# Memory cross attention by halves of the tokens, beside the query products and the output products

## Chip, cores and metric

The kernel runs on one core of a Trainium2 chip. The metric is the time of one execution on the device, in microseconds (us). Before the change it is 3581.82 us, the median of 3 runs (3581.07 to 3585.02).

## What is computed

Two transformer blocks for one sequence of 256 tokens and a width of 2048, in fp32. The change touches one sub-layer of the second block, the attention of the tokens to a memory of 256 rows with 4 heads of 128:

```python
def memory_cross_attention(h, mem_n, w_q, w_kv, w_o):
    B, S, _ = h.shape
    q = (h @ w_q).reshape(B, S, N_MEM_HEADS, HEAD_DIM)
    kv = (mem_n @ w_kv).reshape(B, -1, 2, N_MEM_HEADS, HEAD_DIM)
    k, v = kv[:, :, 0], kv[:, :, 1]
    s = jnp.einsum('bshd,bmhd->bhsm', q, k).astype(jnp.float32) * HEAD_DIM ** -0.5
    p = jax.nn.softmax(s, axis=-1).astype(v.dtype)
    o = jnp.einsum('bhsm,bmhd->bshd', p, v).reshape(B, S, MEM_WIDTH)
    return o @ w_o

# within a layer of second_block
        x = x + memory_cross_attention(rms_norm_2(x, g_cross[l]), rms_norm_2(mem, g_mem[l]),
                                       w_cq[l], w_ckv[l], w_co[l])
        x = x + conv_glu_ffn(rms_norm_2(x, g_ffn[l]), w_up[l], conv_w[l], conv_b[l], w_down[l])
```

The keys and values of the memory are made earlier, ahead of the self attention of the block.

## The kernel before

**Tiling.** The 256 tokens are two halves of 128 (`tt` = 0 and 1). PSUM has eight banks of 128x512. Banks 0 to 3 form two pairs (`pairs[0]` is banks 0 and 1, one for each token half, `pairs[1]` is banks 2 and 3); banks 4 to 7 serve transposes, scores and the like. Weights are read as a stream of slots of 128x2048 (four blocks of 128 input rows and 512 output columns). SyncE's queue loads slot n into one of two raw buffers once the low part of slot n-2 is made (`lo_ready`). ScalarE makes the high part of a slot in a reduced-mantissa fp32 form (`split_high`, L682), VectorE the low part as the difference (`split_low`, L690). There are four places for high and low parts, so slot n's high part waits until slot n-4 has been used (`slots_used`). A product of 128x128 by 128x512 is three matmuls: high by high, high by low, low by high (L723 to L725, and L779 to L781 with a transposed attention output, `YH` and `YL`, as left operand).

**Slots.** 435 to 438 hold the query weights (`CROSS_SLOT` is 435), 439 to 442 the output weights, from 443 on those of the feed-forward layer. Splits run three slots ahead (`LEAD`).

**Order.** Each engine has one queue, written out by hand, and waits on semaphores. `first_products` multiplies the normalised rows, which it transposes group by group, with the four query slots; in the last slot, block by block, it does token half 0 and then half 1. `cross_tensor`, `cross_scalar` and `cross_vector` then do the attention, each step for both token halves before the next: ScalarE evacuates the queries (L828) behind the high parts of slots 439, 440 and 441; TensorE transposes them (L3007), VectorE copies them (L3066); TensorE makes scores (L3014), VectorE maxima (L3070) and their scaling (L3073), ScalarE exponentials with their sums (L3050), head by head; TensorE transposes the weights (L3021), VectorE copies them (L3076), TensorE multiplies with the values (L3029), VectorE scales (L3081), TensorE transposes the result (L3036), ScalarE makes its high part `YH` (L3056), VectorE the low part `YL` (L3088). Scores, weights and values are fp32; one such matmul shows as two instructions. Then `last_products` makes the output products: token half 0 into banks 0 to 3, one output slot after the other, then token half 1 likewise. `last_out` on VectorE adds each bank to the residual and takes its statistics (`add_half`, L808 and L812), then normalises the half's rows for the feed-forward layer. `last_splits` and `turn_high` are ScalarE's side. GpSimd takes powers for the norms and makes the low parts of slots 443 and 444 once rows are normalised.

Of the kernel before, what the change touches and what calls it, by code (L numbers as in the profile page):

```python
# [24 lines left out]
P = 128  # L25
T = 256
# [314 lines left out]
def program(nc, a, keep):  # L341
# [303 lines left out]
    kT_ready = sem("kT_ready")  # L645
    cq_nat = sem("cq_nat")
# [63 lines left out]
    def products(pe, n, chunks, width, pair, first, last, xh=XH, xl=XL, k0=0, cols=None, done=True, only=None,  # L710
# [15 lines left out]
        if done:  # L726
            ins.then_inc(slots_used, 1)

# [55 lines left out]
    def first_products(pe, claims, n, width, pair, i, source):  # L784
# [13 lines left out]
        products(pe, n.plus(3), 4, width, pair, False, True, k0=12)  # L798
# [100 lines left out]
    def last_out(dve, slot, i, norm, begun=False):  # L899
# [3 lines left out]
        for c in range(4):  # L903
            add_half(dve, slot, 0, c)
# [2093 lines left out]
    CROSS_BANKS = (6, 7, 4, 5)  # L2998
    HEADS = range(MEM_HEADS)

    def cross_tensor(pe, claims):
        first_products(pe, claims, At(CROSS_SLOT), N, 0, 6, src)
        pe.wait_ge(kT_ready, 1)
        pe.wait_ge(cq_nat, 1)
        for h in HEADS:
            for tt in range(TT):
                ins = nc.tensor.transpose(bank[4 + h // 2][:, (h % 2) * T + tt * P:(h % 2) * T + tt * P + P],  # L3007
                                          nat[:, 0, tt, h * P:h * P + P], ident)
        ins.then_inc(cqT_done, 1)
        qT = nat[:, 1, :, :].rearrange("p t (h n) -> p (t h) n", n=T)  # L3010
        pe.wait_ge(cqT_ready, 1)
        for h in HEADS:
            for tt in range(TT):
                ins = nc.tensor.matmul(bank[CROSS_BANKS[h]][:, tt * T:tt * T + T], qT[:, h, tt * P:tt * P + P],  # L3014
                                       memk[:, h, :], start=True, stop=True)
            ins.then_inc(cs_done, 1)
        for h in HEADS:
            pe.wait_ge(cprob_ready, h + 1)
            for kc in range(TT):
                for tt in range(TT):  # L3020
                    ins = nc.tensor.transpose(bank[CROSS_BANKS[h]][:, kc * T + tt * P:kc * T + tt * P + P],  # L3021
                                              cprob[:, h, tt, kc * P:kc * P + P], ident)
            ins.then_inc(cpT_done, 1)
        wait(pe, free[1], claims.claim(1))
        for h in HEADS:
            pe.wait_ge(cpT_ready, h + 1)
            for tt in range(TT):
# [4 lines left out]
        ins.then_inc(cpv_done, 1)  # L3032
        pe.wait_ge(co_nat, 1)
        for h in HEADS:
            for tt in range(TT):
                ins = nc.tensor.transpose(bank[4 + h // 2][:, (h % 2) * T + tt * P:(h % 2) * T + tt * P + P],  # L3036
                                          nat[:, 0, tt, h * P:h * P + P], ident)
        ins.then_inc(coT_done, 1)
        pe.wait_ge(col_ready, 1)
        last_products(pe, claims, CROSS_SLOT + 4, 7, src)  # L3040

    def cross_scalar(act):
        for s in range(4):
            split_high(act, At(CROSS_SLOT + s + LEAD))
        evacuate(act, nat[:, 0, :, :], 0, At(CROSS_SLOT + 3))
        act.drain().then_inc(cq_nat, 1)
        for h in HEADS:
            act.wait_ge(cmax_ready, h + 1)
            for tt in range(TT):
                ins = nc.scalar.activation(cprob[:, h, tt, :], bank[CROSS_BANKS[h]][:, tt * T:tt * T + T], ACT.Exp,  # L3050
                                           scale=SCALE["flat"], bias=cmax[:, h, tt:tt + 1],
                                           accum_out=csum[:, h, tt:tt + 1])
            act.drain().then_inc(cprob_ready, 1)
        act.wait_ge(coT_done, 1)
        for b in range(2):
            nc.scalar.activation(YH[:, 2 * b:2 * b + 2, :].rearrange("p h t -> p (h t)"), bank[4 + b][:, :], ACT.Copy)  # L3056
        act.drain().then_inc(coh_ready, 1)
        last_splits(act, CROSS_SLOT + 4, 7)

    def cross_vector(dve):  # L3060
        for s in range(4):
            split_low(dve, At(CROSS_SLOT + s + LEAD))
        dve.wait_ge(cqT_done, 1)
        qT = nat[:, 1, :, :].rearrange("p t (h n) -> p (t h n)", n=T)
        for b in range(2):
            ins = nc.vector.tensor_copy(qT[:, b * N:b * N + N], bank[4 + b][:, :])  # L3066
        dve.drain().then_inc(cqT_ready, 1)
        for h in HEADS:
            dve.wait_ge(cs_done, h + 1)
            nc.vector.tensor_reduce(cmax[:, h, :], bank[CROSS_BANKS[h]][:, :].rearrange("p (t k) -> p t k", t=TT),  # L3070
                                    axis=AX.X, op=ALU.max, negate=True)
            dve.drain()
            nc.vector.tensor_scalar(cmax[:, h, :], cmax[:, h, :], SCALE["flat"], None, ALU.mult).then_inc(cmax_ready, 1)  # L3073
        for h in HEADS:
            dve.wait_ge(cpT_done, h + 1)
            nc.vector.tensor_copy(cprobT[:, h, :], bank[CROSS_BANKS[h]][:, :]).then_inc(cpT_ready, 1)  # L3076
        nc.vector.reciprocal(csum[:, :, :], csum[:, :, :])
        dve.drain()
        dve.wait_ge(cpv_done, 1)
        for tt in range(TT):  # L3080
            ins = nc.vector.tensor_tensor(nat[:, 0, tt, :].rearrange("p (h n) -> p h n", n=P),  # L3081
                                          pairs[1][tt][:, :].rearrange("p (h n) -> p h n", n=P),
                                          csum[:, :, tt:tt + 1].to_broadcast([P, MEM_HEADS, P]), ALU.mult)
        ins.then_inc(free[1], 1)
        dve.drain().then_inc(co_nat, 1)
        dve.wait_ge(coh_ready, 1)
        for b in range(2):
            nc.vector.tensor_tensor(YL[:, 2 * b:2 * b + 2, :].rearrange("p h t -> p (h t)"), bank[4 + b][:, :],  # L3088
                                    YH[:, 2 * b:2 * b + 2, :].bitcast(F32).rearrange("p h t -> p (h t)"), ALU.subtract)
        dve.drain().then_inc(col_ready, 1)  # L3090
        last_out(dve, CROSS_SLOT + 4, 7, rms_norm(8, acc, src))


# [299 lines left out]
```

## Time and profile before

| | |
|---|---|
| median of 3 runs | 3581.82 us (3581.07 to 3585.02) |
| profiled execution, its own time | 3577.95 us |
| span of its instructions | 3576.3 us |
| mean granted TensorE clock | 0.979 |
| TensorE busy | 3392.8 us, 95% |
| VectorE busy | 2403.4 us, 67% |
| ScalarE busy | 1541.6 us, 43% |
| GpSimd busy | 232.0 us, 6% |

All durations are of the one profiled execution; its times count from the first instruction of the span. A granted clock of 1.00 is 2.4 GHz, one of 0.50 is 1.2 GHz. A row of a timeline joins equal instructions that follow each other: for several its duration is from the first's start to the last's end. Instructions of one engine can overlap, so that a matmul of 0.39 us can follow another after 0.23 us. In brackets stands how long the engine had been idle and what released it; "DVEq" or "ACTq" is a drain or semaphore step of that engine's queue.

### The profile page before, as it was taken

The numbers are of one execution on the slowest core, as the hardware profiler recorded it, in microseconds if no ns is written. First come the engines' busy times: TensorE is split into PE (matmuls) and PEld (weight loads), VectorE is DVE, ScalarE is ACT, GpSimd is POOL, SyncE is SP. The second block draws the span as 40 slices with busy tenths as digits, with TensorE's granted clock in tenths as the row PEclk, the third lists the DMA queues.
The fourth block names the chain that finished last, engine by engine and source line by source line (L and its number), as shares of the span: only waits on it lengthen the run. The fifth ranks groups of instructions, "written<-read, shape, count | busy, mean of one in ns | idle before, by whom it ended". The sixth has DMA issues, their size and how long they took to land.

```text
span 3576.3 us, 48700 instructions
## 1 busy us (share of the span) xinstructions
PE 3392.8 (95%) x18186; PEld 2915.8 (82%) x18186; DVE 2403.4 (67%) x3128; ACT 1541.6 (43%) x1873; POOL 232.0 (6%) x256
## 2 busy tenths in 40 slices
PE   7899999989999998998899999999997999999998
PEld 6688888867888877886899898888996788888886
DVE  5677777775555566666899967766566666656555
ACT  3344444434444444443576653333443343443442
POOL 0000000010000013001332200000001100000000
PEclk9899999989999999999899999999999999999999
DMA  6455555545444444443332356656675355555553
GB/s 222 165 201 204 205 200 199 200 144 197 174 176 176 178 173 151 142 163 106 142 107 107 108 194 219 219 215 225 249 246 186 140 193 185 188 188 177 194 182 127
DMA packets 89366, 640.82 MB, mean 179 GB/s; under 512 B 10256, under 2 KB 10336, under 8 KB 12320
## 3 DMA queue, kind: packets, MB, share of 16 engines
q1 hardware_dynamic: 83376, 605.07, 46.9%
q0 software_dynamic: 5872, 34.13, 2.8%
q8 instruction: 80, 1.31, 0.1%
q14 instruction: 38, 0.31, 0.0%
HBM read 635.93 MB, written 3.23 MB: 179 GB/s over the span
## 4 chain that ended last, share of the span: by engine, by line
PE 61%; issue 16%; DVE 13%; DVEq 4%; DMA 3%; ACT 2%; POOL 1%; ACTq 0%; POOLq 0%; SPq 0%
PE banks L723 16%; PE banks L725 16%; PE banks L724 16%; DVE WL L690 4%; DMA raw<-in_stream 3%; DVE xc L1322 1%; ACT WH L682 1%; PE banks L740 1%; PE banks L741 1%; PE banks L742 1%; PE banks L1475 1%; PE banks L779 1%; DVEq L2534 1%; PE banks L781 1%; PE banks L780 1%
## 5 line engine op out<-in xcount | busy, mean ns | idle before, releaser
L690 DVE TENSOR_TENSOR WL<-raw,WH 128x2048 fp32r<-128x2048 f32 (+2 forms) x565 | 1191.9, 2112 | 672.9 <-ACT WH L682 659.6
L682 ACT ACTIVATE WH<-raw 128x2048 fp32r<-128x2048 f32 (+2 forms) x575 | 1019.5, 1775 | 1114.8 <-DMA raw<-in_stream 641.6
L723 PE MATMUL banks<-WH,XH 128*128 128x512 f32 (+2 forms) x2784 | 1059.8, 381 | 38.0 <-POOL WL L706 9.7
L725 PE MATMUL banks<-WH,XL 128*128 128x512 f32 (+2 forms) x2784 | 1036.3, 372 | 0.0
L724 PE MATMUL banks<-WL,XH 128*128 128x512 f32 (+2 forms) x2784 | 1035.2, 372 | 0.0
L723 PEld LDWEIGHTS banks<-WH,XH 128*128 128x128 f32 x2784 | 528.5, 190 | 126.7 <-issue 35.0
L725 PEld LDWEIGHTS banks<-WH,XL 128*128 128x128 f32 x2784 | 527.6, 190 | 81.2
L724 PEld LDWEIGHTS banks<-WL,XH 128*128 128x128 f32 x2784 | 528.7, 190 | 78.1 <-issue 1.7
L723 PE MATMUL banks<-WH,YH 128*128 128x512 f32 x976 | 392.7, 402 | 12.2 <-DVE acc L821 9.4
L724 PE MATMUL banks<-WL,YH 128*128 128x512 f32 x976 | 386.4, 396 | 0.0
L725 PE MATMUL banks<-WH,YL 128*128 128x512 f32 x976 | 385.5, 395 | 0.0
L723 PEld LDWEIGHTS banks<-WH,YH 128*128 128x128 f32 x976 | 183.3, 188 | 63.3 <-issue 15.8
L740 PE MATMUL banks<-XH,WH 128*128 128x256 f32 x768 | 225.8, 294 | 1.0 <-DVE XL L881 1.0
L741 PE MATMUL banks<-XH,WL 128*128 128x256 f32 x768 | 220.2, 287 | 0.0
L742 PE MATMUL banks<-XL,WH 128*128 128x256 f32 x768 | 219.8, 286 | 0.0
L725 PEld LDWEIGHTS banks<-WH,YL 128*128 128x128 f32 x976 | 183.2, 188 | 44.1
L724 PEld LDWEIGHTS banks<-WL,YH 128*128 128x128 f32 x976 | 183.4, 188 | 43.3 <-issue 1.7
L821 DVE TENSOR_TENSOR acc<-acc,banks 128x512 f32<-128x512 f32 x272 | 173.3, 680 | 34.9 <-PE banks L725 34.5
L980 POOL TENSOR_TENSOR powout<-powin,con 128x1 f32<-128x1 f32 (+2 forms) x33 | 28.7, 871 | 2049.8 <-DVE powin L967 1152.1
L740 PEld LDWEIGHTS banks<-XH,WH 128*128 128x128 f32 x768 | 150.6, 196 | 6.6 <-issue 5.1
L741 PEld LDWEIGHTS banks<-XH,WL 128*128 128x128 f32 x768 | 150.8, 196 | 0.0
L742 PEld LDWEIGHTS banks<-XL,WH 128*128 128x128 f32 x768 | 150.2, 196 | 0.0
(421 smaller groups left out, 3569.6 us busy)
## 6 DMA issues: line engine op xcount, KB each, us to landing
raw<-in_stream SPq DMA_DIRECT2D x571, 1024.0 KB, 4.8
gain<-in_gains POOLq DMA_DIRECT2D x9, 1024.0 KB, 5.3
arow<-acs_scratch POOLq DMA_DIRECT2D x8, 1024.0 KB, 5.1
offs<-in_ln_b POOLq DMA_DIRECT2D x4, 1024.0 KB, 9.0
acc<-in_x SPq DMA_DIRECT2D x2, 1024.0 KB, 7.3
raw<-in_stream SPq DMA_DIRECT2D x4, 512.0 KB, 6.0
toep<-rvec_scratch POOLq DMA_DIRECT2D x4, 512.0 KB, 7.6
out_y<-src SPq DMA_DIRECT2D x2, 1024.0 KB, 3.9
```

The costliest lines, as they stand in the source:

```text
L682: nc.scalar.activation(WH[:, n.first % PARTS, at], raw[:, n.first % RAWS, at], ACT.Copy).then_inc(hi_ready, 1)
L690: nc.vector.tensor_tensor(WL[:, n.first % PARTS, at], raw[:, n.first % RAWS, at], WH[:, n.first % PARTS, at].bitcast(F32), ALU.subtract).t ...
L723: nc.tensor.matmul(out, xh[:, k0 + k, at], wh[:, k, lo:hi], start=start, stop=False)
L724: nc.tensor.matmul(out, xh[:, k0 + k, at], wl[:, k, lo:hi], start=False, stop=False)
L725: ins = nc.tensor.matmul(out, xl[:, k0 + k, at], wh[:, k, lo:hi], start=False, stop=stop)
L740: nc.tensor.matmul(out, wh[:, k, at], XH[:, 4 * s + k, :], start=start, stop=False)
L741: nc.tensor.matmul(out, wl[:, k, at], XH[:, 4 * s + k, :], start=False, stop=False)
L742: ins = nc.tensor.matmul(out, wh[:, k, at], XL[:, 4 * s + k, :], start=False, stop=stop)
L779: nc.tensor.matmul(out, YH[:, k, at], wh[:, k, :], start=k == 0, stop=False)
L780: nc.tensor.matmul(out, YH[:, k, at], wl[:, k, :], start=False, stop=False)
L781: ins = nc.tensor.matmul(out, YL[:, k, at], wh[:, k, :], start=False, stop=k == chunks - 1)
L821: ins = nc.vector.tensor_tensor(at, at, pairs[pair][tt][:, :], ALU.add)
```

## The change

The attention runs by token halves, and the two halves' chains are shifted against each other and against the dense products on both sides:

- In the last query slot, TensorE does all of token half 0 first and signals it (`cq_half`). Half 1 follows in two parts, and the transposes of half 0's queries stand between them.
- Banks are assigned by token half: 4 and 5 to half 0, 6 and 7 to half 1. A bank of scores holds two heads of one token half, and is reused for the transposed weights; the values go to one bank of the half's own, no longer to pair 1.
- TensorE's order between the products is: scores of half 0, query transposes of half 1, weight transposes of half 0, scores of half 1, values of half 0, head transposes of half 0, weight transposes of half 1. Then the output products of token half 0 start. The values of half 1 come after the first output slot, the head transposes of half 1 after the second; the wait for half 1's low part comes ahead of token half 1's products.
- ScalarE evacuates each half for itself; the high parts of slots 441 and 442 move behind the high part of half 0's result. VectorE likewise: the low part of slot 441 comes after the weight copies of half 1, that of 442 within the half-sums, as do the scaling and the low part of half 1.
- Maxima and exponentials are for two heads of one half at a time; a weights copy of 128x512 becomes two of 128x256 with a strided target. Several drains ahead of a signal become a signal on the instruction itself.

The arithmetic is the same. The diff, cut to its core:

```diff
-    def last_products(pe, claims, slot, i, source, chunks=4, begun=(0, 0, 0, 0)):
+    def last_products(pe, claims, slot, i, source, chunks=4, begun=(0, 0, 0, 0), beside=None):
 
         for tt in range(TT):
             for c in range(4):
+                if beside is not None:
+                    beside(tt, c)
                 if c % 2 == 0 and (tt or not begun[c]):
...
+        def values_of(tt):
+
+            pe.wait_ge(cpT_ready, 2 * tt + 2)
+            for h in HEADS:
                 for kc in range(TT):
-                    ins = nc.tensor.matmul(pairs[1][tt][:, h * P:h * P + P],
+                    ins = nc.tensor.matmul(value_bank(tt)[:, h * P:h * P + P],
                                            cprobT[:, h, kc * T + tt * P:kc * T + tt * P + P],
                                            memv[:, kc, h * P:h * P + P], start=kc == 0, stop=kc == 1)
...
+        def second_half(tt, c):
+
+            if (tt, c) == (0, 1):
+                values_of(1)
+            if (tt, c) == (0, 2):
+                turn_heads(1)
+            if (tt, c) == (1, 0):
+                pe.wait_ge(col_ready, 2)
+
+        n = At(CROSS_SLOT)
+        first_products(pe, claims, n, N, 0, 6, src, ends=False)
+        products(pe, n.plus(3), 4, N, 0, False, True, k0=12, tts=(0,), done=False).then_inc(cq_half, 1)
+        products(pe, n.plus(3), 4, N, 0, False, True, k0=12, tts=(1,), done=False, only=(0, 1))
+        turn_query(0)
+        products(pe, n.plus(3), 4, N, 0, False, True, k0=12, tts=(1,), only=(2, 3))
+        pe.wait_ge(kT_ready, 1)
+        for b in range(2):
+            scores_of(0, b)
+        turn_query(1)
+        for b in range(2):
+            turn_weights(0, b)
+        for b in range(2):
+            scores_of(1, b)
+        values_of(0)
+        turn_heads(0)
+        for b in range(2):
+            turn_weights(1, b)
         pe.wait_ge(col_ready, 1)
-        last_products(pe, claims, CROSS_SLOT + 4, 7, src)
+        last_products(pe, claims, CROSS_SLOT + 4, 7, src, beside=second_half)
 
     def cross_scalar(act):
-        for s in range(4):
+        for s in range(3):
             split_high(act, At(CROSS_SLOT + s + LEAD))
-        evacuate(act, nat[:, 0, :, :], 0, At(CROSS_SLOT + 3))
+        act.wait_ge(cq_half, 1)
+        nc.scalar.activation(nat[:, 0, 0, :], bank[0][:, :], ACT.Copy)
         act.drain().then_inc(cq_nat, 1)
-        for h in HEADS:
-            act.wait_ge(cmax_ready, h + 1)
...
+        act.wait_ge(slots_used, CROSS_SLOT + 4)
+        nc.scalar.activation(nat[:, 0, 1, :], bank[1][:, :], ACT.Copy).then_inc(free[0], 1)
+        act.drain().then_inc(cq_nat, 1)
+        for tt in range(TT):
+            for b in range(2):
+                act.wait_ge(cmax_ready, 2 * tt + b + 1)
+                for x in range(2):
+                    h = 2 * b + x
+                    nc.scalar.activation(cprob[:, h, tt, :], score_bank(tt, b)[:, x * T:x * T + T], ACT.Exp,
+                                         scale=SCALE["flat"], bias=cmax[:, h, tt:tt + 1], accum_out=csum[:, h, tt:tt + 1])
+                act.drain().then_inc(cprob_ready, 1)
         act.wait_ge(coT_done, 1)
+        nc.scalar.activation(YH[:, :, 0:P], column_bank(0).rearrange("p (h t) -> p h t", h=4), ACT.Copy).then_inc(coh_ready, 1)
+        split_high(act, At(CROSS_SLOT + 3 + LEAD))
+        split_high(act, At(CROSS_SLOT + 4 + LEAD))
+        act.wait_ge(coT_done, 2)
+        nc.scalar.activation(YH[:, :, P:T], column_bank(1).rearrange("p (h t) -> p h t", h=4), ACT.Copy).then_inc(coh_ready, 1)
+        last_splits(act, CROSS_SLOT + 4, 7, True)
+
+    def cross_vector(dve):
...
+        def second_half(c):
+
+            if c == 1:
+                scaled(1)
+                split_low(dve, At(CROSS_SLOT + 4 + LEAD))
+            if c == 2:
+                low_columns(1)
+
+        for s in range(3):
+            split_low(dve, At(CROSS_SLOT + s + LEAD))
+        query_columns(0)
         for b in range(2):
...
+            maxima(0, b)
+        query_columns(1)
         for b in range(2):
...
+            weight_columns(0, b)
+        nc.vector.reciprocal(csum[:, :, 0:1], csum[:, :, 0:1])
         dve.drain()
...
         for b in range(2):
...
+            maxima(1, b)
+        scaled(0)
+        low_columns(0)
+        for b in range(2):
+            weight_columns(1, b)
+        nc.vector.reciprocal(csum[:, :, 1:2], csum[:, :, 1:2])
+        dve.drain()
+        split_low(dve, At(CROSS_SLOT + 3 + LEAD))
+        last_out(dve, CROSS_SLOT + 4, 7, rms_norm(8, acc, src), True, beside=second_half)
```

## Rows read from the trace of the kernel before

**Rows 1.** The page: busy time of the engines, share of the span, instructions.
```profile
PE 3392.8 (95%) x18186; PEld 2915.8 (82%) x18186; DVE 2403.4 (67%) x3128; ACT 1541.6 (43%) x1873; POOL 232.0 (6%) x256
```

**Rows 2.** Windows: stretch, length, busy PE, PEld, DVE, ACT, POOL, clock, DMA share, GB/s.
```profile
2749.00:2756.70 7.70, 7.70 (x35) 6.21 (x34) 4.40 (x2) 3.84 (x2) 0.00 (x0) 1.00 0.41 134
2756.70:2784.00 27.30, 15.44 (x82) 12.72 (x81) 12.28 (x21) 9.43 (x22) 0.00 (x0) 0.81 0.27 107
2784.00:2809.00 25.00, 25.00 (x106) 20.11 (x107) 16.03 (x22) 5.35 (x5) 5.58 (x4) 0.93 0.14 46
```

**Rows 3.** Chain of waits, 2749 to 2785: start, us, what.
```profile
2754.47 4.64 DMA raw<-in_stream
...
2764.17 0.69 DVE nat L3066
2764.86 0.64 DVEq L3067
...
2775.26 3.59 PE banks L3029 x32
```

**Rows 4.** Timeline of TensorE's matmuls, 2751 to 2784: start, us, line, idle before.
```profile
2751.32 0.39 PE L723 MATMUL banks<-WH,XH 128*128 128x512 f32 x1
...
2756.53 0.39 PE L725 MATMUL banks<-WH,XL 128*128 128x512 f32 x1
2762.19 1.94 PE L3007 MATMUL banks<-con,nat 128*128 128x128 f32 x8 [5.27 <-ACTq L3046]
2765.54 6.32 PE L3014 MATMUL banks<-memk,nat 128*128 128x256 f32 x16 [1.41 <-DVEq L3067]
...
2773.48 0.66 PE L3021 MATMUL banks<-con,toep 128*128 128x128 f32 x4 [0.74 <-ACTq L3053]
...
2780.26 1.09 PE L3036 MATMUL banks<-con,nat 128*128 128x128 f32 x8 [1.43 <-DVEq L3085]
2783.90 0.50 PE L779 MATMUL banks<-WH,YH 128*128 128x512 f32 x1 [2.55 <-DVEq L3090]
```

**Rows 5.** Timeline of ScalarE, 2752 to 2800.
```profile
2752.64 1.92 ACT L682 ACTIVATE WH<-raw 128x2048 fp32r<-128x2048 f32 x1 [0.67 <-DMA raw<-in_stream]
2759.13 1.91 ACT L682 ACTIVATE WH<-raw 128x2048 fp32r<-128x2048 f32 x1 [4.57 <-DMA raw<-in_stream]
2760.95 1.07 ACT L828 ACTIVATE nat<-banks 128x512 f32<-128x512 f32 x2
...
2768.62 0.47 ACT L3050 ACTIVATE toep<-banks,cmax 128x256 f32<-128x256 f32 x1 [6.61 <-DVE cmax L3073]
...
2769.45 0.20 ACT L3050 ACTIVATION_READ_ACCUMULATOR toep<-banks,cmax 128x1 f32 x1
...
2799.82 1.92 ACT L682 ACTIVATE WH<-raw 128x2048 fp32r<-128x2048 f32 x1 [15.28 <-PE banks L781]
```

**Rows 6.** Windows of the three stretches at the lower clock, 2729 to 2788.
```profile
2729.87:2733.28 3.41, 3.41 (x10) 2.67 (x9) 3.09 (x6) 0.00 (x0) 3.41 (x2) 0.50 0.74 255
2760.60:2770.80 10.20, 7.20 (x20) 5.78 (x21) 5.30 (x7) 2.90 (x10) 0.00 (x0) 0.50 0.34 127
2784.47:2787.88 3.41, 3.41 (x10) 2.64 (x9) 2.29 (x1) 0.07 (x1) 0.00 (x0) 0.50 0.00 0
```

**Rows 7.** Timeline of VectorE, 2754 to 2798.
```profile
2754.60 2.29 DVE L690 TENSOR_TENSOR WL<-raw,WH 128x2048 fp32r<-128x2048 f32 x1 [0.29 <-ACT WH L682]
...
2768.42 0.17 DVE L3073 TENSOR_SCALAR cmax<-cmax 128x2 f32<-128x2 f32 x1
...
2796.96 0.69 DVE L808 TENSOR_TENSOR acc<-acc,banks 128x512 f32<-128x512 f32 x1 [1.34 <-PE banks L781]
2797.74 0.69 DVE L812 BATCH_NORM_STATS2 stats<-acc 128x6 f32<-128x512 f32 x1
```

**Rows 8.** Groups by line and shape, VectorE, 2600 to 2720: busy us, mean ns.
```profile
L1594 DVE COPY probT<-banks 128x384 f32<-128x384 f32 x5 | 2.7, 537 | 0.0
L1630 DVE SCALAR_TENSOR_TENSOR YL<-banks,YH 128x256 fp32r<-128x256 f32 x6 | 2.5, 420 | 2.2 <-ACT YH L1530 2.2
```

More of the change, by code:

```diff
@@ L645, in program @@
     kT_ready = sem("kT_ready")
+    cq_half = sem("cq_half")
     cq_nat = sem("cq_nat")
@@ L782, in half_products, with first_products @@
         return ins
-    def first_products(pe, claims, n, width, pair, i, source):
+    def first_products(pe, claims, n, width, pair, i, source, ends=True):
         wait(pe, free[pair], claims.claim(pair))
@@ L797, in first_products @@
         pe.wait_ge(xl_ready, 8 * i + 8)
-        products(pe, n.plus(3), 4, width, pair, False, True, k0=12)
+        if ends:
+            products(pe, n.plus(3), 4, width, pair, False, True, k0=12)
     def add_half(dve, slot, tt, c):
@@ L897, in statistics, with last_out @@
             nc.vector.bn_stats(stats[:, tt, c, :], source[:, tt, c * N:c * N + N])
-    def last_out(dve, slot, i, norm, begun=False):
+    def last_out(dve, slot, i, norm, begun=False, beside=None):
         if not begun:
@@ L903, in last_out @@
         for c in range(4):
+            if beside is not None:
+                beside(c)
             add_half(dve, slot, 0, c)
@@ new lines, in score_bank, with column_bank, value_bank, turn_query @@
+    def score_bank(tt, b):
+        return bank[4 + 2 * tt + 1 - b]
+    def column_bank(tt):
+        return bank[4 + 2 * tt]
+    def value_bank(tt):
+        return bank[4 + 2 * tt + 1]
+    def cross_tensor(pe, claims):
+        qT = nat[:, 1, :, :].rearrange("p t (h n) -> p (t h) n", n=T)
+        def turn_query(tt):
+            pe.wait_ge(cq_nat, tt + 1)
+            for h in HEADS:
+                ins = nc.tensor.transpose(column_bank(tt)[:, h * P:h * P + P], nat[:, 0, tt, h * P:h * P + P], ident)
+            ins.then_inc(cqT_done, 1)
+        def scores_of(tt, b):
+            pe.wait_ge(cqT_ready, tt + 1)
+            for x in range(2):
+                h = 2 * b + x
+                ins = nc.tensor.matmul(score_bank(tt, b)[:, x * T:x * T + T], qT[:, h, tt * P:tt * P + P], memk[:, h, :],
+                                       start=True, stop=True)
+            ins.then_inc(cs_done, 1)
+        def turn_weights(tt, b):
+            pe.wait_ge(cprob_ready, 2 * tt + b + 1)
+            for x in range(2):
+                for kc in range(TT):
+                    ins = nc.tensor.transpose(score_bank(tt, b)[:, x * T + kc * P:x * T + kc * P + P],
+                                              cprob[:, 2 * b + x, tt, kc * P:kc * P + P], ident)
@@ L3023, in cross_tensor @@
             ins.then_inc(cpT_done, 1)
[L3024 to L3027, printed above, removed]
+        def values_of(tt):
+            pe.wait_ge(cpT_ready, 2 * tt + 2)
+            for h in HEADS:
                 for kc in range(TT):
-                    ins = nc.tensor.matmul(pairs[1][tt][:, h * P:h * P + P],
+                    ins = nc.tensor.matmul(value_bank(tt)[:, h * P:h * P + P],
                                            cprobT[:, h, kc * T + tt * P:kc * T + tt * P + P],
@@ L3031, in cross_tensor, with turn_heads @@
                                            memv[:, kc, h * P:h * P + P], start=kc == 0, stop=kc == 1)
[L3032 to L3038, printed above, removed]
+            ins.then_inc(cpv_done, 1)
+        def turn_heads(tt):
+            pe.wait_ge(co_nat, tt + 1)
+            for h in HEADS:
+                ins = nc.tensor.transpose(column_bank(tt)[:, h * P:h * P + P], nat[:, 0, tt, h * P:h * P + P], ident)
+            ins.then_inc(coT_done, 1)
@@ L3054, in cross_scalar @@
-        act.wait_ge(coT_done, 1)
-        for b in range(2):
[L3056 to L3064, printed above, removed]
-        for b in range(2):
[L3066 to L3077, printed above, removed]
-        dve.drain()
[L3079 to L3086, printed above, removed]
-        for b in range(2):
[L3088 to L3091, printed above, removed]
@@ new lines, in cross_scalar @@
+        act.wait_ge(slots_used, CROSS_SLOT + 4)
[4 more added lines that the diff above has]
+                act.wait_ge(cmax_ready, 2 * tt + b + 1)
+                for x in range(2):
+                    h = 2 * b + x
+                    nc.scalar.activation(cprob[:, h, tt, :], score_bank(tt, b)[:, x * T:x * T + T], ACT.Exp,
+                                         scale=SCALE["flat"], bias=cmax[:, h, tt:tt + 1], accum_out=csum[:, h, tt:tt + 1])
+                act.drain().then_inc(cprob_ready, 1)
```

55 lines of the change are left out of this document (30 added, 25 removed).

## The prediction

> **What bounds the kernel now.** I read four views: the page's busy shares, then a table of windows over the end of the cross attention, then in that stretch the chain of waits, then the timeline of each engine. TensorE is busy 95% of the span [rows 1], so time is to be had only where it stands idle or runs slow. The windows show such a place [rows 2]: TensorE is fully busy up to 2756.7 and again from 2784.0, and between them it is busy 15.4 of 27.3 us, at a granted clock of 0.81. The chain of waits tells why [rows 3]: each step of attention is one link, done for both halves of the tokens, and nothing lies beside it: a stream load that ScalarE has to wait for, the evacuation of the queries, their transposes, scores, maxima, exponentials, values, scaling, transposes of the heads, and their high and low parts. From the last query product (starts at 2756.53) to the first output product (2783.90) it is 27.4 us [rows 4].
>
> Two things in it are not attention. ScalarE has the high part of slot 441 ahead of the evacuation; it waits 4.57 us for that load and so evacuates only at 2760.95 [rows 5], 4 us after the products' end. And the chain's long waits bring the low clock: after waits of 5.27 and 2.55 us [rows 4] the granted clock is 0.50, the lower of the two levels, for 10.2 and for 3.4 us [rows 6].
>
> **The change, part by part.** I lay out the new order from the first matmul of the last query slot, 24 matmuls ahead of the stretch's end, one each 0.2275 us (from 2751.32 to 2756.53 are 23 steps [rows 4]); all before it is unchanged. "+x" is x us of an engine.
>
> (1) Query products by halves. Twelve matmuls of half 0 end at 2754.1, results at 2754.2. ScalarE is done with the high part of slot 440 at 2754.56 [rows 5]; it evacuates half 0 at once (+0.58, 1.07 for two [rows 5]), and after its drain (0.17, as from 2762.02 to 2762.19 before) TensorE may turn it from 2755.3. TensorE has six matmuls of half 1 until 2755.4, then 4 transposes (+0.44: eight take 1.09 at full clock [rows 4]), six more matmuls until 2757.2. VectorE has the low part of slot 440 until 2756.9 [rows 7], copies the turned queries (+0.69) and lets the scores start at 2757.5. TensorE waits 0.3 us. ScalarE evacuates half 1 beside this, by 2758.2. The 4.57 us wait is gone from the chain because slot 441's high part now comes much later.
>
> (2) Chain of half 0. Scores of two heads: the trace has no full-clock total for them; 32 fp32 instructions of 128 columns take 3.59 us [rows 3], 0.112 each, so four of 256 columns take 0.9 by doubling (the upper bound is the 6.32 for 16, mostly at the low clock [rows 4], 1.6). So 2757.5 to 2758.4 and to 2759.3. A result reaches VectorE 0.2 us later; the maximum takes 0.69, as a whole bank does in any step, and with its drain (0.1) and scaling (0.17 [rows 7]) 0.95; two exponentials take 1.03 (2768.62 to 2769.65 [rows 5]) and 0.1 to reach TensorE. Thus the weights of the first pair can be turned at 2760.7, of the second at 2761.7. In between TensorE turns the queries of half 1 (2759.3 to 2759.8) and then waits 0.9, turns (+0.44), waits 0.6, turns until 2762.2. It then has the scores of half 1 (+1.8, to 2764.0) and the values of half 0 (16 instructions, +1.8, to 2765.8). VectorE beside it copies query columns and weights. A weights copy is now two of 128x256. No copy of that shape is in the stretch; bounds are 0.42 (another PSUM read of 128x256 [rows 8]) and 0.69 (the whole bank); I take 0.42, since the shape is the same and a 128x384 copy takes 0.54 [rows 8]. That is +0.5 us on VectorE in all, hidden behind TensorE's 3.6 us of scores and values.
>
> Here a rule of the Trainium skill speaks against the change: "VectorE: DVE Perf Modes", section "Rules for kernel authors", says to keep the number of Vector operations down, since each has its own flush. The rows agree that halving a tile does not halve the time (0.42 against 0.69 [rows 8, 3]). By that rule it costs 0.5 us where VectorE is the bound and nothing elsewhere.
>
> (3) Rest of half 0: scaling 2766.0 to 2766.7 (TensorE waits 0.9), transposes until 2767.2, high part until 2768.0 (+0.6), low part until 2768.7. TensorE turns the weights of half 1 beside it (exponentials done at 2765.3 and 2766.3), until 2768.1, and starts the output products at **2768.8**, where it was 2783.90: **-15.1 us**.
>
> (4) Half 1 beside the output products. Inserted into TensorE's queue: values (+1.8) and 4 transposes (+0.4): **+2.2 us**. Do they wait? Values need weight copies that VectorE ends at 2770.3, and come at 2771.6. The transposes come at 2776.2 and need the scaling, which stands in VectorE's queue behind the low part of slot 441 and the first half-sum. Slots 441 and 442 get their high parts on ScalarE from 2768.0 to 2771.9 (1.91 each [rows 5]; 441 lands at 2759.1 as before [rows 3], and 442 some 5 us after slot 440's low part, at 2762), VectorE's low part of 441 runs until 2772.8 (2.29 [rows 7]), half-sum and statistics until 2774.3 (0.78 + 0.69 [rows 7]), scaling until 2775.0, low part of 442 until 2777.3, second half-sum until 2778.7, low columns until 2779.4. TensorE needs 441 at 2776.7, 442 at 2779.5 and the low columns at 2782.3: no wait. VectorE is full from 2768.8 to 2780.9 and meets the fourth half-sum, at 2782.4, with 1.5 us to spare.
>
> (5) Clock. The longest TensorE wait in this order is 0.9 us. The low stretches followed waits of 5.27 and 2.55; after the 1.43 us ahead of the transposes at 2780.26 their eight took 1.09 us, full clock [rows 4]. So I let the low stretch at 2784.47 go: there eight matmuls took 0.43 instead of 0.23: **-1.6 us**.
>
> Behind: the first token half is done with the fourth half-sum (2796.96 before [rows 7]). What follows hangs on it: the high part of slot 443 starts when the first output slot is free (15.28 us waited for TensorE [rows 5]), the GpSimd low parts after the normalised rows. SyncE's queue loads 443 after 441's low part (now 2772.8) and 444 after 442's (now 2777.3); a load lands in 4.64 us [rows 3], in 8 were it far slower, while they are wanted from about 2785 and 2792. GpSimd's own queue has nothing in the stretch. So the shift is handed on whole.
>
> Sum: -15.1 + 2.2 - 1.6 = **-14.5 us**. Against the profiled execution (3577.95, span 3576.3) 3563.45. That execution lies 3.87 under the median of the runs, 3581.82; on the median's scale **3567.3**.
>
> **Rivals.**
> (A) The clock falls in the new chain. For it: between 2759 and 2769 TensorE waits five times within 10 us, 3 us in all, so its work is thin, though no wait is long. Against it: after a wait of 0.74 in the old chain [rows 4] the values behind it ran at full clock [rows 3]. Price: 1.6 us for one low stretch of 3.4, as in (5): 3568.9, or 3570.5 for two. The page "TensorE: Matmul & The Clock Gate" of the Trainium skill, section "A second HAM failure mode: psum-queue depth-cycling", has just this: many small pauses between groups of matmuls make the clock swing.
> (B) VectorE becomes the bound beside the output products. It has 1.5 us of slack; weight copies at 0.69 take 1.1 of it, and three more late semaphores the rest. Price up to 4 us: 3568 to 3571. The scores at the upper bound in (2) come to the same.
> (C) The change does not do what it says: the start of the next stage is set by something that doesn't move (the stream, slot 444), and the 14.5 us are waited for there: 3581.8. Against it: ScalarE's 15.28 us wait for TensorE [rows 5] says that the data are early.
> (D) Slower. The low clock, once entered in the broken-up chain, stays through all 96 output matmuls. Each then costs 0.2 us more: 96 x 0.2 = 19, of which 1.6 are there before, and the chain itself some 8: -15.1 + 2.2 + 17.4 + 8 = +12.5, 3594. It decides from about 75 slow matmuls. Against it: the low stretch at 2784.47 ended after 3.4 us of unbroken matmuls, and so did that at 2729.87 [rows 6].
>
> **How the numbers follow.** Forecast 0.55, (A) 0.27, (B) 0.10, (C) 0.05, (D) 0.03. About 0.2%, 7.2 us, is what a measurement of this kernel can tell from no change. Forecast, (A) and (B) are faster by more than that: 0.92; (C) is no change, 0.05; (D) slower, 0.03. The range: downward 1.5 us for links that are shorter than taken (the dropped drains of 0.65 [rows 3]) and the 3.9 us that an execution can lie under the median, of which I take most: 3562. Upward two low stretches (3570.5) and VectorE's bound of some 2 us more: 3573.
>
> **What would show it.** Right: the first output product some 15 us earlier relative to the last query product's end (11.6 us behind it instead of 27.1); no ScalarE wait for a load between the query products and the evacuation; values and transposes between the output products with under 0.3 us of waiting; the clock 1.0 from the scores on; the fourth half-sum about 25 us after the last query product's end instead of 40. Wrong: a stretch at 0.50 in the chain (A), TensorE waiting for VectorE's low parts or low columns among the output products (B), the same start of the next stage with a longer wait ahead (C).

## The result, and the profile after

The changed kernel takes 3571.2 us, the median of 13 runs (3563.47 to 3578.89), beside 3585.02 us of the kernel before, also of 13 (3574.11 to 3589.28). The ratio is **0.9968**, with a 95% interval of 0.9958 to 0.9978: faster by 11.5 us, between 8 and 15. The two medians themselves differ by 13.8 us, which lies inside that interval; in what follows the ratio counts. The kernel before was thus 3.2 us slower in 13 runs than the 3581.82 of its first three. The profiled execution took 3569.43 us, with a span of 3567.8.

I measure the stretch that the change touches by itself, from the first matmul of slot 438 (the last query slot) to the fourth half-sum, and call it the **local stretch**. Before it goes from 2751.32 to 2796.96 [rows 4, 7], 45.64 us. After it goes from 2756.67 to 2787.57, 30.90 us.

Windows of the kernel before, cut at the start of the output products (stretch, length, busy PE, PEld, DVE, ACT, POOL, clock, DMA share, GB/s):

```profile
2751.32:2783.90 32.58, 20.72 (x106) 16.94 (x104) 16.67 (x22) 11.90 (x24) 0.00 (x0) 0.84 0.27 98
2783.90:2796.96 13.06, 13.06 (x49) 10.45 (x50) 6.44 (x8) 0.64 (x1) 0.00 (x0) 0.87 0.22 80
```

The same of the changed kernel:

```profile
2756.67:2773.84 17.17, 14.57 (x85) 12.20 (x83) 9.89 (x20) 8.55 (x21) 0.00 (x0) 1.00 0.35 124
2773.84:2787.57 13.73, 13.73 (x69) 11.48 (x70) 11.00 (x16) 3.43 (x3) 0.00 (x0) 1.00 0.42 153
```

The 14.74 us split in two. TensorE's idle time falls from 11.86 us (32.58 - 20.72) to 2.60, which is 9.26 us. Its busy time for the same matmuls falls from 33.78 to 28.30, which is 5.48 us, nearly all of it clock: 1.00 instead of 0.84 and 0.87. Of the old busy time 10.6 us ran at 0.50 [rows 6], and at full clock that is half.

TensorE's timeline after, between the query and the output products (compare [rows 4]):

```profile
2760.75 0.60 PE L3023 MATMUL banks<-con,nat 128*128 128x128 f32 x4
...
2762.34 0.39 PE L726 MATMUL banks<-WH,XL 128*128 128x512 f32 x1
2762.57 1.89 PE L3031 MATMUL banks<-memk,nat 128*128 128x256 f32 x8
2764.29 0.60 PE L3023 MATMUL banks<-con,nat 128*128 128x128 f32 x4
2765.70 0.66 PE L3040 MATMUL banks<-con,toep 128*128 128x128 f32 x4 [0.81 <-ACTq L3107]
2766.82 0.66 PE L3040 MATMUL banks<-con,toep 128*128 128x128 f32 x4 [0.47 <-ACTq L3107]
2767.31 1.89 PE L3031 MATMUL banks<-memk,nat 128*128 128x256 f32 x8
2769.04 1.95 PE L3049 MATMUL banks<-small,toep 128*128 128x128 f32 x16
2771.77 0.66 PE L3058 MATMUL banks<-con,nat 128*128 128x128 f32 x4 [0.78 <-DVE nat L3146]
2772.26 1.04 PE L3040 MATMUL banks<-con,toep 128*128 128x128 f32 x8
2773.84 0.51 PE L783 MATMUL banks<-WH,YH 128*128 128x512 f32 x1 [0.54 <-DVE YL L3154]
...
2776.75 1.95 PE L3049 MATMUL banks<-small,toep 128*128 128x128 f32 x16
...
2781.34 0.60 PE L3058 MATMUL banks<-con,nat 128*128 128x128 f32 x4
```

Four waits are left, of 0.81, 0.47, 0.78 and 0.54 us. The values (2776.75) and head transposes (2781.34) of half 1 stand among the output products without a wait. On VectorE, the fourth half-sum has 1.34 us of idle time ahead of it, as before:

```profile
2779.44 2.28 DVE L691 TENSOR_TENSOR WL<-raw,WH 128x2048 fp32r<-128x2048 f32 x1
...
2783.02 0.67 DVE L3154 TENSOR_TENSOR YL<-banks,YH 128x512 fp32r<-128x512 f32 x1
2784.77 0.69 DVE L813 TENSOR_TENSOR acc<-acc,banks 128x512 f32<-128x512 f32 x1 [1.07 <-PE banks L785]
...
2787.57 0.69 DVE L813 TENSOR_TENSOR acc<-acc,banks 128x512 f32<-128x512 f32 x1 [1.34 <-PE banks L785]
```

So the local stretch is 14.7 us shorter, yet the span only 8.5. Behind the stretch little changes (779.3 us before, 780.2 after). The rest lies ahead of it: slot 438 is reached 5.35 us later (2756.67 instead of 2751.32), in work that the change doesn't touch. And the ratio says 11.5, not 14.7. The experiments take up this difference first, then the terms of the sum.

### The profile page after: what moved, and what is told of

It reads as the page before. It is cut to its first block, busy times and chain, and to the rows that moved or that the text cites. A ratio compares the mean times of both kernels' runs of the same rounds, so it can differ in the third digit from the quotient of the medians.

```text
span 3567.8 us, 48702 instructions
## 1 busy us (share of the span) xinstructions
PE 3393.2 (95%) x18186; PEld 2916.9 (82%) x18186; DVE 2406.1 (67%) x3133; ACT 1541.5 (43%) x1873; POOL 231.3 (6%) x256
## 4 chain that ended last, share of the span: by engine, by line
PE 63%; issue 16%; DVE 12%; DVEq 4%; ACT 2%; DMA 2%; POOL 1%; ACTq 0%; POOLq 0%; SPq 0%
PE banks L724 17%; PE banks L726 17%; PE banks L725 17%; DVE WL L691 4%; DMA raw<-in_stream 2%; PE banks L742 1%; DVE xc L1329 1%; PE banks L743 1%; PE banks L744 1%; ACT WH L683 1%; POOL WL L707 1%; PE banks L1482 1%; DVEq L2541 1%; PE banks L783 1%; PE banks L785 1%
```

## The experiments

### The changed kernel again, and the kernel before again

> The changed kernel itself once more, unchanged. Measured so far: from the first matmul of slot 438 to the fourth half-sum 45.64 us before and 30.90 after, 14.7 us less, but the span only 8.5 less, because slot 438 is reached 5.35 us later (2756.67 instead of 2751.32), in work that the change does not touch. Theory (chance): 30.9 +- 0.3 again in the local stretch, and slot 438 reached at any time between some 2747 and 2760, with no tie to the kernel; the ratio to the kernel before near 0.996 (14.7 of 3585), inside 0.995 to 0.998. Rival (the change costs something upstream, by its code or its extra semaphore): slot 438 again at 2756 to 2757, and in all further kernels with this change, against 2751 to 2752 in those without; ratio 0.997 or above.

Measured: local stretch 30.91 us, slot 438 reached at 2755.31. Ratio 0.9975 (0.9966 to 0.9984), 9.0 us. The local value repeats; neither the time of slot 438 nor the ratio decides between the two. The gain by the ratio is again below 14.7 us, so the other side of the comparison is in question: how long the old stretch takes in other executions of the kernel before.

> The kernel before itself, unchanged, for two numbers: the ratio of a kernel to itself, and the local stretch (first matmul of slot 438 to the fourth half-sum) in another execution. Open is why the changed kernel is 14.7 us shorter in the local stretch of every trace so far (30.90 and 30.91 against 45.64), but only 9 to 11.5 in the ratios. Theory (where the low clock falls in the old chain differs from execution to execution, so 45.64 was a dear one): local stretch here between 40 and 45, ratio 1.000 +- 0.001. Rival 1 (the local gain is 14.7 always, and the rest is spread upstream, where slot 438 was reached at 2751 to 2765 so far): 45.6 +- 0.3 again, slot 438 anywhere in that spread. Rival 2 (the profile of before had a short upstream because it lacks the change): slot 438 at 2751 to 2752 again.

> The kernel before once more, for a third trace of it: the same expectations as for the second. Two values for the local stretch that differ by more than 1 us decide for the theory, three of 45.6 for the first rival.

Measured: local stretches **42.73** and **41.93** us, and slot 438 at 2758.78 and 2755.59. The ratio of the kernel to itself is 0.9997 (0.9988 to 1.0006). The numbers are as the theory had them: the 45.64 on which my sum rests was the longest of three. Its reason, the low clock, is only a part of it, as the rows below show. Both rivals fall. Slot 438 is reached late in the kernel before as well (2758.78), so no cost of the change upstream shows; one of a few us could not be seen beside this scatter. Over the thirteen usable traces of either kind it is reached between 2751.32 and 2766.60, and the first trace of before was the earliest of all.

Where the old chain differs from one execution to the next shows in three rows. The load of slot 439 in the chain of waits, in the first, second and third trace:

```profile
2742.24 7.80 DMA raw<-in_stream
```

```profile
2749.75 5.70 DMA raw<-in_stream
```

```profile
2746.55 4.82 DMA raw<-in_stream
```

It sets when the high and low part of slot 439 are done. The load of 441 starts behind that low part, and its high part is what the evacuation waited for. ScalarE had the high part of 441 done 9.7, 7.8 and 6.9 us after slot 438's start. TensorE's timeline of the second and of the third trace, at the first transposes:

```profile
2767.73 1.84 PE L3007 MATMUL banks<-con,nat 128*128 128x128 f32 x8 [3.35 <-ACTq L3046]
```

```profile
2763.59 1.07 PE L3007 MATMUL banks<-con,nat 128*128 128x128 f32 x8 [2.40 <-ACTq L3046]
```

TensorE waited 3.35 and 2.40 us there, and 5.27 in the first trace [rows 4]. The windows of the two traces:

```profile
2758.78:2788.55 29.77, 19.96 (x106) 16.30 (x104) 15.27 (x22) 11.24 (x23) 0.00 (x0) 0.88 0.31 106
2788.55:2801.51 12.96, 12.96 (x49) 10.40 (x50) 6.44 (x8) 0.63 (x1) 0.00 (x0) 0.88 0.22 81
```

```profile
2755.59:2783.21 27.62, 18.80 (x105) 15.38 (x103) 14.28 (x22) 11.23 (x23) 0.00 (x0) 0.93 0.33 115
2783.21:2797.52 14.31, 14.31 (x49) 11.45 (x50) 6.44 (x8) 0.64 (x1) 0.00 (x0) 0.78 0.20 73
```

Idle time is 9.81 and 8.82 us (11.86 in the first), busy time 32.92 and 33.10 (33.78). So it is mostly the wait that varies, by 3 us; the low clock costs 4.6 to 5.5 us against the changed kernel's 28.30 each time, only in different places: in the third trace more of it falls on the output products (clock 0.78). The mean of the three is 43.43, and the change is worth 12.5 us against it, 11.0 to 14.7 by trace.

> The changed kernel in a third trace. 30.90 and 30.91 us so far. Theory (its chain has neither the wait for a load nor one long enough to bring the low clock, so it does not vary): 30.9 +- 0.2, clock 1.0 all through. Rival (two equal values were luck, the clock falls in some executions): 32.5 or 34.

Measured: 30.90 us, as expected, with the clock at 1.00 in both windows:

```profile
2756.91:2774.09 17.18, 14.58 (x85) 12.21 (x84) 9.88 (x19) 8.59 (x21) 0.00 (x0) 1.00 0.33 124
2774.09:2787.81 13.72, 13.72 (x69) 11.48 (x70) 11.00 (x15) 3.42 (x3) 0.00 (x0) 1.00 0.44 153
```

Three traces within 0.01 us: the change takes not only time out of the stretch but also its scatter, which was 3.7 us in three traces of before. A fourth profiled execution of the kernel before took 6369 us, at a granted clock of 0.863, and is left out.

### One part undone: slot 441's high part ahead of the evacuation

```diff
     def cross_scalar(act):
-        for s in range(3):
+        for s in range(4):
             split_high(act, At(CROSS_SLOT + s + LEAD))
...
-        split_high(act, At(CROSS_SLOT + 3 + LEAD))
         split_high(act, At(CROSS_SLOT + 4 + LEAD))
```

> The changed kernel, but the high part of slot 441 on ScalarE stands ahead of the evacuation of the queries again, as in the kernel before. Theory: its load follows the low part of slot 439 (ends at 2756.7 in the changed kernel's trace) and lands 4.7 us later, its high part takes 1.9, so half 0 is evacuated from about 2763.3 instead of 2759.6. TensorE then waits some 3.3 us ahead of the transposes in the middle of slot 438's last products, and all that follows shifts: local stretch 30.9 + 3.3 = 34.2 us, or up to 36 if the wait brings the low clock. Rival (the order of this part is hidden, as the chain is set by VectorE, whose low part of slot 440 ends at 2760.9): 30.9 to 32.

Measured: **34.18** us, +3.28; ratio 0.9983 (0.9974 to 0.9992). ScalarE's timeline and TensorE's first transposes:

```profile
2761.27 1.91 ACT L683 ACTIVATE WH<-raw 128x2048 fp32r<-128x2048 f32 x1 [3.03 <-DMA raw<-in_stream]
2763.08 0.58 ACT L3095 ACTIVATE nat<-banks 128x512 f32<-128x512 f32 x1
```

```profile
2763.74 0.66 PE L3023 MATMUL banks<-con,nat 128*128 128x128 f32 x4 [3.07 <-ACTq L3096]
```

ScalarE waits for the load, TensorE for ScalarE, and everything behind shifts by that. The place of this one instruction in ScalarE's queue carries 3.3 us of the gain. The rival falls.

### One part alone: the kernel before with slot 441 moved back

```diff
     def cross_scalar(act):
-        for s in range(4):
+        for s in range(3):
             split_high(act, At(CROSS_SLOT + s + LEAD))
...
         act.drain().then_inc(coh_ready, 1)
+        split_high(act, At(CROSS_SLOT + 3 + LEAD))
         last_splits(act, CROSS_SLOT + 4, 7)
...
     def cross_vector(dve):
-        for s in range(4):
+        for s in range(3):
             split_low(dve, At(CROSS_SLOT + s + LEAD))
...
         dve.drain().then_inc(col_ready, 1)
+        split_low(dve, At(CROSS_SLOT + 3 + LEAD))
         last_out(dve, CROSS_SLOT + 4, 7, rms_norm(8, acc, src))
```

> The kernel before, with one edit: high and low part of slot 441 stand behind the high and low part of the attention's result. Nothing is done by halves. Theory (the wait for the load is one term of its own, 4 us of the 14.7): the evacuation starts at 0.2 us behind the last query product instead of 4.2, the local stretch is 45.64 - 4.0 = 41.6 us, and 40 if a low stretch goes with it. Rival (the wait is only covered by the next one): 45 us, as the output products would wait for the low part of slot 441 instead, which they need 5.6 us after their start.

Measured: **39.61** us; ratio 0.9991 (0.9982 to 1.0000). TensorE's wait ahead of the query transposes is now

```profile
2771.94 1.06 PE L3007 MATMUL banks<-con,nat 128*128 128x128 f32 x8 [1.30 <-ACTq L3046]
```

So this edit alone, without any halves, takes 3.8 us from the mean of the kernel before (43.43); against its three traces it is 2.3 to 6.0, and this kernel has one trace. The evacuation no longer waits for the load. The rival, that the next stage would wait instead, falls: TensorE has no wait among the output products.

The low clock is still there, and it comes behind short waits. The scores are the next step after the transposes just shown; below are their row and a window from their start:

```profile
2774.41 5.38 PE L3014 MATMUL banks<-memk,nat 128*128 128x256 f32 x16 [1.41 <-DVEq L3068]
2774.41:2777.70 3.29, 3.29 (x8) 2.66 (x9) 0.86 (x2) 0.20 (x1) 0.00 (x0) 0.50 0.00 0
```

The clock was 1.00 up to these scores, and from slot 438's first matmul on TensorE's only waits before them were 1.30 and 1.41 us.

### One part undone: the query products whole

```diff
-        first_products(pe, claims, n, N, 0, 6, src, ends=False)
-        products(pe, n.plus(3), 4, N, 0, False, True, k0=12, tts=(0,), done=False).then_inc(cq_half, 1)
-        products(pe, n.plus(3), 4, N, 0, False, True, k0=12, tts=(1,), done=False, only=(0, 1))
+        first_products(pe, claims, n, N, 0, 6, src)
         turn_query(0)
-        products(pe, n.plus(3), 4, N, 0, False, True, k0=12, tts=(1,), only=(2, 3))
...
-        act.wait_ge(cq_half, 1)
+        act.wait_ge(slots_used, CROSS_SLOT + 4)
```

> The changed kernel, but slot 438 is multiplied whole, block by block with both token halves, as before; half 0's queries are evacuated and turned only behind it. Everything after that is as in the change. Theory (overlap with the query products is worth the time from half 0's end to the slot's end, less what ScalarE and VectorE still have to do then): evacuation at 0.2 us after the last product, turned 1.2 us after it, copied at 2.2, so the scores start 2.2 us behind the last product instead of at once: local stretch 30.9 + 1.9 = 32.8 us. Rival (the query overlap is the larger part of the gain, as it takes the first links of the chain out): 36 us or more.

Measured: **32.92** us; ratio 0.9974 (0.9964 to 0.9984). The overlap with the query products is worth 2.0 us, as worked out; two waits appear, of 0.71 us ahead of the transposes and 0.87 ahead of the scores.

### One part undone: half 1 ahead of the output products

```diff
...
+        values_of(1)
+        turn_heads(1)
-        pe.wait_ge(col_ready, 1)
-        last_products(pe, claims, CROSS_SLOT + 4, 7, src, beside=second_half)
+        pe.wait_ge(col_ready, 2)
+        last_products(pe, claims, CROSS_SLOT + 4, 7, src)
```

with ScalarE and VectorE in the same order, slots 441 and 442 behind.

> The changed kernel, but half 1's chain is finished ahead of the output products: values, scaling, transposes, high and low part of half 1 stand before them, and nothing stands between them. Theory: the output products start 6.1 us later (weight copies end at 2775.1 in the changed kernel's trace, then values 1.8, scaling 0.9, transposes 0.5, high part 0.8, low part 0.7), the 2.2 us of inserted work are gone from among them, so +3.9: local stretch 34.8 us, 36.4 if the waits bring one low stretch. Rival (the inserted work and the fuller queue of VectorE cost as much as the earlier start gives): 31 to 32.

Measured: **38.47** us, +7.6 where I expected +3.9, or +5.5 with one low stretch; ratio 0.9986 (0.9977 to 0.9995). TensorE's timeline and the windows:

```profile
2772.91 2.50 PE L3049 MATMUL banks<-small,toep 128*128 128x128 f32 x16 [1.87 <-DVE toep L3140]
2776.19 1.12 PE L3058 MATMUL banks<-con,nat 128*128 128x128 f32 x4 [0.78 <-DVE nat L3148]
2778.72 0.80 PE L783 MATMUL banks<-WH,YH 128*128 128x512 f32 x1 [1.41 <-DVE YL L3156]
```

```profile
2754.40:2778.72 24.32, 18.20 (x106) 15.13 (x104) 13.34 (x26) 9.19 (x22) 0.00 (x0) 0.91 0.25 87
2778.72:2792.87 14.15, 14.15 (x49) 11.29 (x50) 8.54 (x8) 2.81 (x2) 0.00 (x0) 0.79 0.40 148
```

Busy time is 32.35 us, 4.05 more than in the change, and that is the clock; idle time 6.12, 3.5 more. So the chain's own part is about what I expected, and the clock's is more than twice. This is the largest part of the change, 7.6 us in this one trace, and about half of it is clock. It also corrects a belief of the prediction, that the length of the longest wait tells whether the clock falls. Here it fell in the values behind the wait of 1.87 us, the longest up to there, and in the kernel before with slot 441 moved behind 1.30 and 1.41. With slot 441's high part moved forward (above) it stayed at 1.00 through a wait of 3.07, which had dense products on both sides. That the dense products keep the clock up fits all these rows; no two kernels here had the same waits with and without the products.

### VectorE's slack beside the output products

```diff
         nc.vector.reciprocal(csum[:, :, 1:2], csum[:, :, 1:2])
         dve.drain()
+        for x in range(2):
+            nc.vector.tensor_tensor(nat[:, 1, 0, :], nat[:, 1, 1, :], nat[:, 1, 1, :], ALU.add)
+            dve.drain()
         split_low(dve, At(CROSS_SLOT + 3 + LEAD))
```

The second kernel has `range(6)`.

> The changed kernel with two further VectorE operations of 128x512 (about 0.8 us each with a drain, 1.6 in all) that change nothing, ahead of the low part of slot 441, where half 1's weights have been copied. It asks for VectorE's slack beside the output products. Theory: the head transposes of half 1 (2781.34 in the changed kernel's trace) come 1.8 us after the scaling they need (ends at 2779.53), so 1.6 us of delay are free: local stretch 30.9 to 31.0. Rival (VectorE is the bound there): 32.5.

> The same with six such operations, 4.7 us. Theory: 1.8 us of them are slack, the rest is waited for ahead of the head transposes: 30.9 + 2.9 = 33.8 us, up to 35.4 if the wait brings a low stretch. Rival (slack of 5 us or more, since TensorE's other needs come later): 31. Rival (VectorE is the bound): 35.6.

Measured: **30.90** us with two, **33.81** with six, where 33.8 was expected. TensorE then waits at the head transposes:

```profile
2783.05 0.66 PE L3058 MATMUL banks<-con,nat 128*128 128x128 f32 x4 [2.68 <-DVE nat L3146]
```

The clock stayed at 1.00 here too, through this wait of 2.68 us between dense products. VectorE is busy 11.00 of the 13.73 us beside the output products of the change and yet does not bind; it has some 1.8 us to spare, and beyond that every microsecond counts in full. Rival (B) of the prediction is thus settled for the change as it is. Both local stretches are of one trace each.

### A refinement

```diff
-        for b in range(2):
-            scores_of(1, b)
+        scores_of(1, 0)
         values_of(0)
+        scores_of(1, 1)
         turn_heads(0)
-        for b in range(2):
-            turn_weights(1, b)
+        turn_weights(1, 0)
         pe.wait_ge(col_ready, 1)
...
```

The rest of the edit puts the weight transposes of half 1's second pair after the first output slot, its values after the second and its head transposes after the third, and orders ScalarE and VectorE to match.

> The changed kernel, refined: the second pair of half 1's scores stands behind half 0's values and fills the wait for the scaling (0.78 us), and that pair's weights are turned after the first output slot, values and head transposes one output slot later each. Theory: the output products start some 0.7 us earlier on TensorE's side (the wait of 0.78 is filled, the turning of one pair moves behind them), and the inserted work grows by 0.44, so local stretch 30.9 - 0.9 to 30.9 - 0.3, 30.0 to 30.6 us, the ratio the same as that of the change. Rival (VectorE's queue becomes the bound, as scaling and low part come one slot later): 31 to 33.

Measured: **31.41** us; ratio 0.9974 (0.9963 to 0.9985). The output products start 16.68 us after slot 438's first matmul, 0.5 earlier than in the change, but the stretch ends 0.5 later. The output products' side takes 14.73 us instead of 13.73: the inserted transposes cost 0.44, and the values now wait 0.29 for VectorE; the remaining 0.3 I have not traced.

```profile
2789.88 2.05 PE L3049 MATMUL banks<-small,toep 128*128 128x128 f32 x16 [0.29 <-DVE toep L3142]
```

The value lies in the rival's range, and a wait for VectorE appeared as it says. By the local stretch no version tried beats the change; the ratios can't tell the two apart.

### The local stretches and the ratios side by side

| kernel | local stretch, us | less than 43.43, us | by the ratio, us (interval) |
|---|---|---|---|
| the change, first measurement | 30.90 | 12.5 | 11.5 (8 to 15) |
| the change, second | 30.91 | 12.5 | 9.0 (5.7 to 12.2) |
| slot 441 ahead of the evacuation | 34.18 | 9.3 | 6.1 (2.9 to 9.3) |
| query products whole | 32.92 | 10.5 | 9.3 (5.7 to 12.9) |
| half 1 ahead of the output products | 38.47 | 5.0 | 5.0 (1.8 to 8.2) |
| refinement | 31.41 | 12.0 | 9.3 (5.4 to 13.2) |
| before, slot 441 moved | 39.61 | 3.8 | 3.2 (0 to 6.4) |

The ratios follow the local stretches roughly in their order, within wide intervals, and lie lower by 1.7 us in the mean. That would vanish if the old stretch took 41.7 us on average instead of 43.43, which is a little under the shortest of its three traces; three traces can't say, and this rest stays open.

One part of the change was not tried alone: the signals set on an instruction in place of a drain ahead of the signal. The rows leave little room for it. In the kernel before, the chain of waits puts 0.64 us down to the drain behind the query copy [rows 3], but VectorE's timeline shows a second copy in that time:

```profile
2764.17 1.29 DVE L3066 COPY nat<-banks 128x512 f32<-128x512 f32 x2 [0.81 <-PE banks L3007]
```

Both copies end at 2765.46 and the scores start at 2765.54 [rows 4], 0.08 us later, with the drain between them. In the kernel with the query products whole, which has no drain there, it is 0.15 us. At the head transposes it is 0.10 us in the kernel before and 0.05 in the change.

## Why the prediction was right or wrong, point by point

**Size.** Forecast -14.5 us and 3567.3; measured 3571.2, and 11.5 us by the ratio (9.0 in the second measurement). The forecast gain lies just inside the first interval (8 to 15) and outside the second (5.7 to 12.2). Sign and order of the chain were right, the size was too large. **The step that failed is the old side of (3)**: "starts the output products at **2768.8**, where it was 2783.90: **-15.1 us**". The new side was right. The start comes 17.17 us after slot 438's first matmul, where 17.5 was forecast. The 2783.90, however, was one execution's, and not a typical one: from slot 438's first matmul it is 32.58 us, and 29.77 and 27.62 in the other two traces. Against their mean, 29.99, the term is -12.8 us. The other two terms, +2.2 - 1.6, come to +0.3 by the means of the traces (13.73 us instead of 13.44), and the sum to -12.5. The rows on which the forecast rests show terms that may vary, a wait for a load and stretches at the low clock [rows 3, 5, 6], and the range gave them nothing: it let the new chain vary, not the old. That 3571.2 still lies between its ends is luck, as the room above 3567.3 was meant for a low clock and a bound by VectorE, and neither came.

**The base.** I put the gain on 3581.82, the median of three; 13 runs gave 3585.02. With the 14.5 us this alone gives 3570.5. I took the profiled execution's 3.87 us under the median for mere scatter; it was a short upstream (slot 438 the earliest of all traces) and a long old stretch at once, and the two hid each other.

**(1) Query products by halves.** Right: no wait for a load, scores 5.9 us after slot 438's start (6.2 forecast; the wait of 0.3 ahead of them did not come), worth 2.0 us for the overlap and 3.3 for slot 441's place.

**(2) Chain of half 0.** Nearly right in its waits: 0.81, 0.47 and 0.78 us, where 0.9, 0.6 and 0.9 were forecast, and 0.54 ahead of the output products, where (3) leaves 0.7. These are four waits, not the five of rival (A). Two weight copies of 128x256 take 0.76 us together on VectorE (0.84 assumed), against 0.69 for a whole bank, so splitting costs little. The Trainium skill's page "VectorE: DVE Perf Modes", section "Rules for kernel authors", says to keep the number of Vector operations down. In this case the two added operations of 128x512 cost nothing, and six cost 2.9 us, the part of them beyond VectorE's slack.

**(3) and (4).** The new side was right. Inserted are 2.3 us (13.73, where the old stretch's 13.06 less its 1.6 of low clock is 11.46; +2.2 forecast), no wait for VectorE, 1.34 us of slack ahead of the fourth half-sum instead of 1.5.

**(5) Clock.** The result was right, the reason was not. The clock was 1.00 in all three traces of the change. But the low clock's whole price was larger than the 1.6 us of this term: 4.6 to 5.5 us of busy time in the old stretch, the rest of it hidden in my -15.1. And a short longest wait does not protect: with half 1 ahead of the output products the clock fell behind waits of at most 1.87 us, and in the kernel before with slot 441 moved behind 1.30 and 1.41.

**The range.** Its lower end took 1.5 us for shorter links, "the dropped drains of 0.65" among them. That was a misreading: this time is the second query copy, as shown under the table.

**Rivals.** (A) did not happen in the change, in three traces; it did in the kernel without the interleaving, with 4 us instead of 1.6. The section "A second HAM failure mode: psum-queue depth-cycling" of the Trainium skill's page "TensorE: Matmul & The Clock Gate" says that frequent small pauses between groups of matmuls make the clock swing. That kernel's trace agrees: the clock fell behind waits of 0.81, 0.47, 0.79 and 1.87 us. The change's own trace, with waits of 0.81, 0.47, 0.78 and 0.54, did not show it. (B) is measured: 1.8 us of slack. (C) and (D) did not happen; behind the stretch the kernel takes 779.3 to 780.6 us in the three traces before and 779.6 to 780.2 in the three after.

## What to carry to other kernels

Before a gain is read off one profile, ask which terms of the old stretch vary from execution to execution (a wait for a load, the clock after idle time), and take them from several traces or give them room in the range. When an engine evacuates for the critical chain, look at what stands ahead of it in its queue: one instruction that waits for a load cost 3 to 4 us here and could be moved behind the chain for nothing. And a chain of short links is best broken up among dense matmuls, which fill the waits; in the one trace without them the clock fell as well, and the two were worth about the same.

## What I had not expected of the hardware

- The same load of 1 MB (slot 439) took 4.82, 5.70 and 7.80 us in three executions of the same program.
- The time at which the same code reaches slot 438 differs by 15 us between executions (2751.32 to 2766.60), while the 780 us behind the stretch vary by about 1 us.
- The lower clock did not follow from the length of one wait: it came behind waits of 1.30 and 1.41 us in one kernel and of at most 1.87 in another, and did not come behind one of 3.07 or of 2.68 between dense products.
- A drain between a VectorE copy and the matmul that needs it added nothing that the rows show: 0.08 us from the copy's end to the matmul with it, 0.15 without.
